# Hybrid decoder trunk: four u products inside the second head's choice, later attention and table steps, six weight pieces into free v slots

## The edit

Four things are changed. After steps 9 to 12 of head 1's first choice, VectorE takes one of the products 0 to 3, which before followed the choice. The first six weight pieces of block 1 are loaded into the v slots 5 to 10 as soon as block 0's second lap has used them; so v gathers 5 to 10 wait for block 1's use of those pieces, and the other pieces move up by six in `wring`. The attention's steps of blocks 1 to 3 get places 1.5 later on all three engines. And of the tables that block 2 makes on VectorE, one step goes from place 27 to 29, and the last one from 28 to 37, behind `norm1`.

```diff
--- before.py
+++ after.py
@@ -62,6 +62,8 @@
 URING, VRING, WRING = 7, 11, 4
 FIRST_SLOTS = WRING + VRING
 FIRST_LAPS = len(range(0, NC, FIRST_SLOTS))
+FREE_SLOT = NC - FIRST_SLOTS * (FIRST_LAPS - 1) - WRING
+AHEAD = VRING - FREE_SLOT
 END = 1.0e9
 LAST_V = PAIR * (NP - 1)
 LAST_BLOCK = NP - 4
@@ -72,6 +74,7 @@
 V_LEAD = 3
 WARM = 2
 FIRST_GATES = 5
+EARLY_DOTS = (9, 10, 11, 12)
 KEEP = 2
 
 
@@ -517,16 +520,23 @@
         sp.dma_start(h[:, 1, :], x[0, P:2 * P, :]).then_inc(x_in[1].sem, 16)
         for n in range(12, NC):
             first_load(n)
+        for c in range(AHEAD):
+            slot = FREE_SLOT + c
+            n = FIRST_SLOTS * (FIRST_LAPS - 2) + WRING + slot
+            sp.wait_ge(chunk_done.sem, FIRST_USE[FIRST_LOADS[n]] + 1)
+            sp.dma_start(vring[:, slot, :], weights_of(0, *CHUNKS[c])).then_inc(f_in[slot].sem, 16)
         for i in range(1, NI):
             if i == TB:
                 sp.wait_ge(*sc_done(1, 2))
                 params(1)
             for c, (name, half) in enumerate(CHUNKS):
-                q = (i - 1) * NC + c
+                q = (i - 1) * NC + c - AHEAD
+                if q < 0:
+                    continue
                 if q < WRING:
                     sp.wait_ge(chunk_done.sem, FIRST_USE[FIRST_LOADS[FIRST_SLOTS * (FIRST_LAPS - 1) + q]] + 1)
                 else:
-                    sp.wait_ge(chunk_done.sem, NC + q - WRING + 1)
+                    sp.wait_ge(chunk_done.sem, NC + AHEAD + q - WRING + 1)
                 sp.dma_start(flat(wring[:, q % WRING, :, :]), weights_of(i // TB, name, half)
                              ).then_inc(w_in[q % WRING].sem, 16)
                 if (name, half) == ("out3", 1):
@@ -559,7 +569,11 @@
                 ins.then_inc(tr_done.sem, 1)
 
         def chunk_in(i, name, half):
-            q = (i - 1) * NC + AT[name, half]
+            q = (i - 1) * NC + AT[name, half] - AHEAD
+            if q < 0:
+                slot = FREE_SLOT + AHEAD + q
+                pe.wait_ge(f_in[slot].sem, 16 * FIRST_LAPS)
+                return vring[:, slot, :].rearrange("p (k c) -> p k c", k=4)
             pe.wait_ge(w_in[q % WRING].sem, 16 * (q // WRING + 1 + FIRST_LAPS))
             return wring[:, q % WRING, :, :]
 
@@ -1138,6 +1152,7 @@
             ins.then_inc(sc_done.sem, 1)
 
         def attention(i):
+            later = 1.5
 
             t = i % 2
             rs = rounds(i)
@@ -1155,15 +1170,15 @@
                 pe.wait_ge(inter_ready.sem, i // 2 + 1)
             scores_of(i, rs[0], *round_heads(i, rs[0]))
             if t == 1:
-                yield place(i, 71.3)
+                yield place(i, 71.3 + later)
                 pe.wait_ge(att_exp.sem, rs[0] + 1)
                 scores_of(i, rs[1], *round_heads(i, rs[1]))
-                yield place(i, 74.3)
+                yield place(i, 74.3 + later)
                 pe.wait_ge(att_exp.sem, rs[1] + 1)
                 turn_probs(i, rs[0], *round_heads(i, rs[0]), M3)
-            yield place(i, 76.3)
+            yield place(i, 76.3 + later)
             turn_probs(i, rs[-1], *round_heads(i, rs[-1]), M2)
-            yield place(i, 78.2)
+            yield place(i, 78.2 + later)
             pe.wait_ge(pT_ready.sem, rs[-1] + 1)
             for hd in range(HEADS):
                 for kb_ in range(t + 1):
@@ -1319,14 +1334,14 @@
                 V.tensor_tensor(nc_, t0, t1, ALU.subtract)
                 fence()
                 if n == 64:
-                    yield 27
+                    yield 29
                 V.tensor_tensor(A, phase_c[:, :, 0:n], psb, ALU.mult)
                 V.tensor_tensor(B, phase_s[:, :, 0:n], pcb, ALU.mult)
                 fence()
                 V.tensor_tensor(phase_s[:, :, n:2 * n], A, B, ALU.add)
                 fence()
                 n *= 2
-            yield 28
+            yield 37
             if layer == 0:
                 dve.wait_ge(c_in.sem, 16)
             cre, cim = c_out[:, 0], c_out[:, 1]
@@ -1415,13 +1430,19 @@
             rs = rounds(i)
             if t == 0:
                 yield place(i, 2)
-                for k in tables(i):
+                made = tables(i)
+                for k in made:
+                    if k > 32:
+                        break
                     yield place(i, k)
             if i >= TB:
                 yield place(i, 32.5)
                 add_y(i - TB)
             yield place(i, 34)
             norm1(i)
+            if t == 0:
+                yield place(i, 37)
+                next(made, None)
             yield place(i, 42)
             dve.wait_ge(*fill_act(i, 1))
             V.tensor_tensor(ga, ab[:, 0:4], row("dt"), ALU.add)
@@ -1548,24 +1570,24 @@
             fence()
             V.tensor_tensor(hn[:, 256:512], M2[:, 0:256], gtmp, ALU.mult)
             V.drain().then_inc(glu_out.sem, 1)
-            yield place(i, 69.8)
+            yield place(i, 69.8 + later)
             att_max_of(i, rs[0], *round_heads(i, rs[0]))
-            yield place(i, 71.4)
+            yield place(i, 71.4 + later)
             att_scales(i, rs[0], *round_heads(i, rs[0]))
             if t == 1:
...
-            yield place(i, 81.9)
+            yield place(i, 81.9 + later)
             dve.wait_ge(*ao_scaled(i, 1))
             V.scalar_tensor_tensor(heads4(hn[:, 512:1024]), heads4(aos), row("lamrest"),
                                    bc(row("dng")[:, None, :], [P, HEADS, P]), ALU.mult, ALU.mult)
@@ -1958,9 +1980,11 @@
             V.tensor_copy(h2T[1][:, 0:2, :], B[5][:, 0:256].rearrange("p (k t) -> p k t", k=2)).then_inc(turned_dve.sem, 1)
             dve.wait_ge(turned_rstd.sem, 1)
             V.tensor_copy(turned_root, B[7][:, 256:257]).then_inc(turned_ready.sem, 1)
-            for h0 in range(2):
-                for _ in top(0, h0, 1):
-                    pass
+            for _ in top(0, 0, 1):
+                pass
+            for step, _ in enumerate(top(0, 1, 1)):
+                if step in EARLY_DOTS:
+                    dot(0, EARLY_DOTS.index(step))
 
         for value, what in ((EPS, eps), (4e-6 * DK, eps_q), (4e-6, eps_k)):
             V.memset(what, value)
@@ -1974,7 +1998,8 @@
             choose = top(n + 1) if n % 4 != 3 else iter(())
             next(choose, None)
             for j in range(PAIR):
-                dot(n, j)
+                if n > 0 or j >= len(EARLY_DOTS):
+                    dot(n, j)
                 if n == 0 and j == FIRST_GATES:
                     gates(0)
                 if j == 0 and n > 0:
@@ -2246,25 +2272,25 @@
             yield place(i, 67.3)
             act.wait_ge(*chunk_done(i, AT["glu", 0] + 1))
             S.activation(gtmp, M2[:, 256:512], ACT.Tanh, scale=0.25).then_inc(glu_tanh.sem, 1)
-            yield place(i, 70.3)
+            yield place(i, 70.3 + later)
             att_exps(i, rs[0], *round_heads(i, rs[0]))
-            yield place(i, 71.8)
+            yield place(i, 71.8 + later)
             att_second(i, rs[0], *round_heads(i, rs[0]))
             if t == 1:
...
-            yield place(i, 81)
+            yield place(i, 81 + later)
             act.wait_ge(*dss_ready(i, 1))
             heads(aos, M3, dss, P)
             S.drain().then_inc(ao_scaled.sem, 1)
@@ -2520,9 +2546,11 @@
                 pool.wait_ge(v_used.sem, q - VRING - V_MORE + 1)
             elif q >= VRING:
                 pool.wait_ge(v_used.sem, q - VRING + 1)
+            elif q >= FREE_SLOT:
+                pool.wait_ge(*chunk_done(1, q - FREE_SLOT + 1))
             elif q == 0:
                 pool.wait_ge(*chunk_done(0, NC))
-            if q >= VRING or q == 0:
+            if q >= FREE_SLOT or q == 0:
                 pool.sem_inc(pool_gate.sem, 1)
             gather(tile, v_tab, idv[(q // PAIR) % 3][:, q % PAIR:q % PAIR + 1], landed)
```

More of the change, by code:

```diff
@@ L1550, in attention @@
             V.drain().then_inc(glu_out.sem, 1)
-            yield place(i, 69.8)
+            yield place(i, 69.8 + later)
             att_max_of(i, rs[0], *round_heads(i, rs[0]))
-            yield place(i, 71.4)
+            yield place(i, 71.4 + later)
             att_scales(i, rs[0], *round_heads(i, rs[0]))
             if t == 1:
-                yield place(i, 72.2)
+                yield place(i, 72.2 + later)
                 att_max_of(i, rs[1], *round_heads(i, rs[1]))
-            yield place(i, 72.8)
+            yield place(i, 72.8 + later)
             att_diff(i, rs[0], *round_heads(i, rs[0]))
             if t == 1:
-                yield place(i, 73.8)
+                yield place(i, 73.8 + later)
                 att_scales(i, rs[1], *round_heads(i, rs[1]))
-                yield place(i, 75.2)
+                yield place(i, 75.2 + later)
                 att_diff(i, rs[1], *round_heads(i, rs[1]))
-            yield place(i, 80)
+            yield place(i, 80 + later)
             dve.wait_ge(*ao_ss(i, 1))
             V.reciprocal(dss, dss).then_inc(dss_ready.sem, 1)
-            yield place(i, 81.9)
+            yield place(i, 81.9 + later)
```

(14 more changed lines are left out.)

## The program it belongs to

```python
for layer in range(DEPTH):                       # DEPTH = 2, SEQ = 256, D_MODEL = 1024, all float32
    hn = rms_norm(h, norm1_g[layer])
    proj = hn @ w_in[layer]
    o_a = gdn_mixer(...)                         # gated DeltaNet, 4 heads
    o_b = s5_mixer(...)                          # diagonal SSM, 16 groups of 64 complex states
    o_c = diff_attn_mixer(...)                   # causal differential attention, 4 heads
    h = h + concat([o_a, o_b, o_c]) @ w_out[layer]
    h = h + peer_ffn(rms_norm(h, norm2_g[layer]), ...)

def peer_ffn(x, wq, keys, u_tab, v_tab):         # per token: 8 heads, the best 16 of 16384 experts each
    q = (x @ wq).reshape(..., PEER_HEADS, 2, PEER_DHALF)
    s = einsum('bthpd,hpnd->bthpn', q, keys)
    sv, si = top_k(s, 16)                        # of 128 keys in each half
    top_s, top_i = top_k(sv[0] + sv[1], 16)      # of 256 candidates
    expert = cand_e[top_i]; gate = softmax(top_s)
    act = gelu(einsum('bthkd,btd->bthk', u_tab[expert], x))
    return einsum('bthk,bthkd->btd', gate * act, v_tab[expert])
```

## Baseline

| What | Value |
|---|---|
| time, median of 3 runs | 1608.88 us (1607.39 to 1609.1) |
| profiled execution: its own time, its span | 1609.35 us, 1607.5 us |
| busy: TensorE, VectorE, ScalarE, GpSimd | 974.1, 1110.9, 292.0, 992.9 us |
| bytes moved by DMA | 628.66 MB, mean 391 GB/s |
| of these by gathers (q0) | 536.94 MB |
| product of one u gather on VectorE (L1686) | 1217 ns each, 462 with `uring` |
| weight piece into `wring` | 512 KB, 7.2 us from issue to landing |
| granted TensorE clock, mean | 0.771 |

### Its profile

The page is one execution under the profiler, slowest core; times in us unless marked ns, Lnnn a source line. Parts: engine busy times, 40 slices in busy tenths (PEclk is TensorE's granted clock), DMA queues, the critical chain, the costliest instruction groups (busy, mean ns, idle before and its releaser), DMA issues.

```text
span 1607.5 us, 18895 instructions
## 1 busy us (share of the span) xinstructions
PE 974.1 (61%) x5966; PEld 570.3 (35%) x5966; DVE 1110.9 (69%) x2868; ACT 292.0 (18%) x830; POOL 992.9 (62%) x1031
## 2 busy tenths in 40 slices
PE   9986797965724358887654347977673424333335
PEld 8875674533400026654430015754350000000001
DVE  5847899785557987777466767779557767676440
ACT  5343431411000023323110013315110000000000
POOL 0003556777666676657657776656757777777774
PEclk9998898977855569989886558989886655555567
DMA  9515999999999999999999999999999999999997
GB/s 377 194 40 204 415 399 419 404 419 419 418 419 419 419 380 419 418 416 405 419 419 419 419 420 419 419 419 368 420 419 419 420 418 419 419 419 418 420 419 309
DMA packets 172899, 628.66 MB, mean 391 GB/s; under 512 B 19200, under 2 KB 19200, under 8 KB 172800
## 3 DMA queue, kind: packets, MB, share of 16 engines
q0 software_dynamic: 147456, 536.94, 82.4%
q1 hardware_dynamic: 25344, 90.53, 14.2%
HBM read 626.34 MB, written 1.05 MB: 390 GB/s over the span
## 4 chain that ended last, share of the span: by engine, by line
DMA 29%; DVE 22%; POOL 17%; PE 13%; issue 13%; DVEq 3%; ACT 2%; POOLq 0%; SPq 0%; ACTq 0%
DMA uring<-in_u_tab,small 22%; PE ps L550 13%; DVE uring L1686 10%; POOL vring L2492 6%; POOL uring L2492 6%; DMA vring<-in_v_tab,small 3%; POOL gd L2492 2%; POOL wring L2492 1%; DMA gd<-in_u_tab,small 1%; DMA rows<-in_rows 1%; DMA uring<-in_v_tab,small 1%; DMA vbuf<-in_v_tab,small 1%; DVE sel L1646 1%; DVE small L1633 1%; DVE sel L1650 0%
## 5 line engine op out<-in xcount | busy, mean ns | idle before, releaser
L1686 DVE CUSTOM_DVE_ANT_0 uring<-uring,ps 128x1024 f32<-128x1024 f32 x462 | 558.6, 1217 | 284.3 <-DMA uring<-in_u_tab,small 264.2
L2492 POOL DMA_INDIRECT uring<-in_u_tab,small x462 | 447.9, 970 | 407.9 <-DVE small L1686 145.1
L550 PE MATMUL ps<-vring,wmat 128*32 128x512 f32 x1748 | 329.2, 877 | 396.6 <-DMA vring<-in_v_tab,small 343.0
L2492 POOL DMA_INDIRECT vring<-in_v_tab,small x437 | 422.8, 967 | 150.9 <-issue 116.1
L550 PEld LDWEIGHTS ps<-vring,wmat 128*32 128x32 f32 x1748 | 59.2, 139 | 587.4 <-DMA vring<-in_v_tab,small 394.9
L550 PE MATMUL ps<-hnT,wring 128*128 128x128 f32 x1296 | 162.3, 282 | 2.1 <-ACT hn L2000 1.0
L550 PEld LDWEIGHTS ps<-hnT,wring 128*128 128x128 f32 x1296 | 152.3, 195 | 25.7 <-issue 19.6
L550 PE MATMUL ps<-wring,hnT 128*128 128x256 f32 x344 | 86.5, 403 | 3.7 <-DMA wring<-in_w_blocks 2.2
L2482 ACT ACTIVATE small<-small 128x32 f32<-128x32 f32 x16 | 3.7, 230 | 441.7 <-DVEq L1695 441.7
L550 PE MATMUL ps<-gd 128*128 128x128 f32 (+1 forms) x508 | 72.4, 295 | 15.4 <-ACT gd L2000 13.6
L550 PEld LDWEIGHTS ps<-gd 128*128 128x128 f32 x508 | 65.5, 201 | 32.0 <-ACT gd L2000 17.6
(11 more groups left out here) (434 smaller groups left out, 1483.2 us busy)
## 6 DMA issues: line engine op xcount, KB each, us to landing
wring<-in_w_blocks SPq DMA_DIRECT2D x126, 512.0 KB, 7.2
vring<-in_w_blocks SPq DMA_DIRECT2D x26, 512.0 KB, 11.7
uring<-in_u_tab,small POOLq DMA_INDIRECT x462, 11.3
vring<-in_v_tab,small POOLq DMA_INDIRECT x437, 11.5
wring<-in_cols SPq DMA_DIRECT2D x3, 512.0 KB, 6.9
sa<-in_rows SPq DMA_DIRECT2D x3, 512.0 KB, 6.4
h<-in_x SPq DMA_DIRECT2D x2, 512.0 KB, 9.3
keysT<-in_keys SPq DMA_DIRECT2D x2, 512.0 KB, 13.6
```

The lines of the kernel that those rows point to most:

```text
L550: return nc.tensor.matmul(o, a, b, start=start, stop=True, skip_group_check=True)
L1686: V.tensor_tensor_reduce(row_, row_, xp, 1.0, 0.0, ALU.mult, ALU.add, dots[:, j:j + 1]).then_inc(dot_done.sem, 1)
L2492: nc.gpsimd.indirect_dma_start(dst, None, table, bass.IndirectOffsetOnAxis(ap=index, axis=0)).then_inc(done.sem, 16)
```

## On the chip

Run time stayed within half a per cent, down by 0.18%.

The changed kernel takes 1605.21 us (median of 19 runs, 1603.17 to 1607.82); before takes 1608.95 us in 19 runs beside it (1606.84 to 1610.08). The ratio is 0.9982, with a 95% interval of 0.9976 to 0.9989: 0.18% or some 3 us faster, where 6.9 us were forecast. The time lies inside the stated range, but the gain stays just short of the 0.2% to which a chance of 0.77 had been given.

What follows compares the result with a forecast made beforehand. From about 160 us to the end the DMA was taken to set the time, with VectorE nearly as full just behind the early weight loads. Terms of 3, 0.5, 1.5 and 2 us sum to 7 us: 1602 us, range 1595 to 1607.5.

Steps and rivals of the forecast that it cites:

- Weights ahead: From about 160 us: six weight pieces, 7.5 us of DMA at 419 GB/s, load earlier for free; 3 us won.
- The reason's other half: From 160 us, with less weight traffic: the v ring can't run far ahead, so only 3 of 7.5 us count.
- Early products: At 140 to 150 us: the eighth gather starts some 2.5 us sooner, at the same VectorE cost; 0.5 us won.
- Tables and attention later: Tables, 570 to 590 us: lighter burst before the norm, about 1.5 us; block 3's attention steps 1.5 places later, about 2.
- the 5.3 us that the forecast counted on: Block 3's attention: VectorE waits 5.3 us for scores, DMA loses 2.5 us there; later steps give back about 2.
- The way to the other side: Later attention delays needed output, and v gathers held by block 1's weights stall: some 5 us beyond the gains, 1614 us.

## Looking back

### Why the prediction had the direction right and the size wrong

The main cause of the gain is the six weight pieces: loaded ahead alone, with nothing else changed, they took the kernel to 0.9980 (0.9971 to 0.9988) of before, and the whole change to 0.9982 (0.9976 to 0.9989). Only part of the 7.5 us of transfers comes out because VectorE sets the pace from 160 to 240 us; the rest turns into idle DMA. "Loss" below is the time by which the DMA falls short of its 419.5 GB/s in a stretch, in us.

- *Weights ahead: 3 of 7.5 us, because VectorE becomes the limit.* Right in its size and its main reason, though the 3 was a judgement and not worked out. Twelve runs of the weights alone win 3.2 us (0.20% of 1608.8); five earlier ones on another chip had given more, 0.9965 (0.9951 to 0.9979). With the pieces ahead, the DMA loses 7.0 to 8.7 us from 160 to 240 us in six profiles; three without them lose 0.7 to 2.4. VectorE gains where it waited for a u gather in that stretch: 2.6 us in before (1.9 and 1.2 us in two other kernels without the pieces ahead), nothing in the changed kernel. Its 54th product starts 141.7 to 143.3 us after the first gather in three kernels without the pieces ahead, and 139.9 to 140.7 us in six with them.

  The test was to leave out most of VectorE's work on block 1's scan: that took the changed kernel from 0.9982 to 0.9951 of before (1600.65 us), and did nothing for before itself (1.0002, 0.9992 to 1.0011); the DMA's loss in the changed kernel fell from 8.2 to 3.2 us, and the 54th product now starts 131.4 us after the first gather, where that of before, relieved in the same way, starts at 138.5.

  The reason's other half, a v ring that can't run far ahead, isn't seen: from 160 to 240 us GpSimd waits 20.8 us to issue u gathers and 0.6 us to issue v gathers, for VectorE both times.

  The Trainium skill, "Perfetto Trace Analysis", section "Optimization Strategy", says that a kernel can have several regimes with a different most-contended engine in each. The trace agrees: the DMA is at 419 GB/s over most of the span, while in this stretch it is at 377 GB/s with VectorE busy for 74.7 of 80 us.
- *Early products: 0.5 us.* Nothing was measured: alone they gave 0.9993 (0.9984 to 1.0002), and the weights with the products 0.9985 (0.9976 to 0.9995). The gathers started sooner, but product 5 came 16.7 us after the first gather, as before (16.8). VectorE has the same work whatever its order. A term of 0.5 us is less than these runs can resolve.
- *Tables and attention later: 1.5 and 2 us.* This is the step that failed, 3.5 of the 7 us: it took two gaps of the DMA for time to be won back, and one closed without the time following, while the other grew wider. With only the tables' and the attention's steps moved the kernel took 0.9991 of before (0.9982 to 1.0000), and moved on top of the weights they gave nothing (0.9980 with them, 0.9980 without). For the tables the gap was there and did close: from 570 to 590 us the DMA loses 2.6 us on average in the six profiles with the old places and 0.9 us in the five with the new ones. (VectorE was near full, 9.58 of 10 us, only in the first half of that gap; in the second it was busy for 7.64.) For block 3's attention nothing came back. VectorE's wait for scores, the 5.3 us that the forecast counted on, stayed at 5.3 to 5.4 us in all profiles: the attention there has two rounds of scores, and later places split the wait into 2.1 and 3.2 us. From 1090 to 1100 us the DMA moves 249 to 285 GB/s with the later places and 295 to 316 without, where it was to rise. On average the DMA loses 1.7 us less from 500 to 900 us (where block 2's wait for scores also fell, from 5.5 to 2.1 us) and 1.8 us more from 1060 to 1160 us.
- *What stays open:* whether block 3's later places are what eats block 2's gain. The two means cancel, but they come from single executions that scatter by 2 us and more. With block 3's attention alone put back, the changed kernel won nothing (0.9980, 0.9971 to 0.9989), and the DMA still lost 8.4 us from 1060 to 1160 us in that profile.
- *The way to the other side* did not come about. V gathers stalled behind block 1's weights are not seen: from 160 to 240 us GpSimd never waits for those pieces. And the later attention cost no time that the runs resolve.

So, by these runs, the sum of 7 us should have been about 3: the term for the weights, and nothing that could be measured for the others.

### What to carry to other kernels

Before counting bytes taken off a full DMA as time, look which engine is nearly as full in the same stretch: here VectorE, busy for 9.74 of 10 us where the gathers had just begun, let through 3 of 7.5 us. To test it, relieve that engine in the kernel before and in the changed one; it is the limit where only one of them gains (here 5 us and 0). A gap of the DMA that closes is not yet time won: here one gap lost 1.7 us less, a later stretch lost 1.8 us more, and the time stayed. So the loss is added up over the whole span, and in several profiles, since one stretch of unchanged code lost from 5.0 to 8.4 us. And a wait that is moved later can return as two shorter ones.

### What the runs showed of the hardware

Where the gathers begin goes with the clock that TensorE is granted in the block 0 mixer, which is the same work in all these kernels until the weight pieces ahead are issued, at 111 us. Windows of before (the granted clock is the third figure from the end):

```profile
40.00:50.00 10.00, 7.35 (x35) 6.08 (x36) 8.73 (x22) 8.71 (x28) 0.00 (x0) 0.83 0.74 295
90.00:100.00 10.00, 9.56 (x51) 7.95 (x52) 5.17 (x15) 4.59 (x16) 0.00 (x0) 0.83 0.12 42
```

and of the changed kernel:

```profile
40.00:50.00 10.00, 7.10 (x50) 5.80 (x49) 8.73 (x22) 8.66 (x28) 0.00 (x0) 1.00 0.85 330
90.00:100.00 10.00, 9.32 (x64) 7.44 (x62) 4.80 (x14) 6.17 (x20) 0.00 (x0) 1.00 0.15 52
```

In both, TensorE is busy for only 7 of 10 us from 40 to 50 us; in one the clock stays at 1.00 (2.4 GHz), in the other the mean falls to 0.83, part of the window at 1.2 GHz. Of eleven profiled executions, the three with 1.00 in both windows issue the first gather at 136.6 to 137.3 us, one with 1.00 and 0.84 at 137.8 us, and the seven with 0.66 to 0.83 in the first window at 139.5 to 140.3 us. Before and changed kernels alike are found among the late ones. The delay arises just where the clock differs: VectorE's operations in the two profiles above start within 0.1 us of each other from 16 to 49.7 us, are 1.05 us later in before at 51.1 us and 1.07 at 93.6, and 2.68 us later from 95.9 us on. This accounts for 2.7 of the 5.3 us between the two profiled spans, and is as large as the change's own effect.

GpSimd's own pace lies close to the DMA's. Three of the changed kernel's first gathers, when the DMA is not yet full (start, us, line):

```profile
138.65 0.94 POOL L2518 DMA_INDIRECT uring<-in_u_tab,small  x1 [0.30 <-issue]
139.90 0.94 POOL L2518 DMA_INDIRECT uring<-in_u_tab,small  x1 [0.30 <-issue]
141.13 0.94 POOL L2518 DMA_INDIRECT uring<-in_u_tab,small  x1 [0.30 <-issue]
```

In neither kernel does a gather follow the one before it by less than 1.23 us. At 1.24 us for the 512 KB of a gather this comes to 423 GB/s, an estimate, against the 419 GB/s that the DMA moves from 1200 to 1560 us. Which of the two sets the pace where gathers run alone isn't shown by any run here.
